# Five adaLN groups moved between the turns behind the output projections, and another order of steps around FFN down

### Which function is being tuned?

```python
for l in range(DEPTH):
    mod = c_act @ w_ada[l] + b_ada[l]
    sh_m, sc_m, g_m, sh_f, sc_f, g_f = jnp.split(mod, 6, axis=-1)
    h = modulate(rms_norm(x, norm_mix_g[l]), sh_m, sc_m)
    proj = h @ w_in[l]
    ...
    y = jnp.concatenate([rms_norm(y_ssm, out_norm_ssm_g[l]),
                         rms_norm(y_attn, out_norm_attn_g[l])], axis=-1) @ w_out[l]
    x = x + g_m[:, None, :] * y
    h = modulate(rms_norm(x, norm_ffn_g[l]), sh_f, sc_f)
    f = dense_swiglu(h, ...) if l % 2 == 0 else moe_swiglu(h, ...)
    x = x + g_f[:, None, :] * f
return rms_norm(x, final_norm_g)
```

### Which lines change?

Of the fourteen groups in the dense FFN nine stand in the gate/up loop, and none in the down loop. Two groups of layer 0's FFN gate and one of layer 1 stand between or right behind the two turns after layer 0's output projection, and the last two groups (layer 1's FFN gate) between the turns after layer 1's. The wait for the `TP` copy behind each `tp_round` goes to the next use of the bank. The last two units of FFN down are computed for token tile 0 first, then for tile 1. The last SwiGLU product of gate/up is made behind the first split of the down loop. `W1` is transposed in four halves instead of two rounds, at four places. Offsets of some buffers change so that these orders are free of overlaps.

```diff
-        FFN_MODS = MODS[10:]
+        GAP_MODS = (MODS[10:13], MODS[22:])
+        FFN_MODS = MODS[13:22]
-        GU_MODS = (0, 1, 2, 3, 5, 6, 7, 8)
-        DOWN_MODS = (0, 1, 3, 4, 6, 7)
+        GU_MODS = (0, 1, 2, 4, 5, 7, 8, 9, 10)
...
+            for mod in GAP_MODS[l][:2]:
+                stream_mod(*mod)
...
+                    if g == 0:
+                        stream_mod(*GAP_MODS[0][2])
...
-                    if n in DOWN_MODS:
-                        stream_mod(*FFN_MODS[len(GU_MODS) + DOWN_MODS.index(n)])
...
# ScalarE, FFN down
-                    high_down(0)
-                    silu(GG - 1)
                     for n in range(GG):
-                        if n:
-                            high_down(n)
-                        act.wait_ge(gu_out, GG if n == 0 else n + 1)
-                        if n >= 2:
-                            act.wait_ge(e_free, SPLITS + 4 * GG + 2 * n - 2)
+                        high_down(n)
+                        act.wait_ge(gu_out, n + 1)
+                        act.wait_ge(e_free, SPLITS + 4 * GG + max(2 * n - 2, 0))
                         nc.scalar.copy(a_hi[:, n % 2], a_T[:, 2 * n:2 * n + 2, :]).then_inc(a_high, 1)
-                        if n - 1 in DOWN_MODS:
-                            mod_copy(*FFN_MODS[len(GU_MODS) + DOWN_MODS.index(n - 1)])
+                        if n == 0:
+                            silu(GG - 1)
+                            mod_copy(*FFN_MODS[-1])
                         if n >= GG - 2:
                             tp_copy(1, n - (GG - 2), 4)
-                    w1_copy(2)
-                    w1_copy(3)
+                    act.wait_ge(e_free, SPLITS + 4 * GG + 2 * (GG - 1))
+                    w1_copy_half(2)
+                    A(head_rs[:, 0:1], head_ss[:, 0:1], ACT.Sqrt)
...
# VectorE, behind FFN down
+                    dve.wait_ge(down_psum, 1)
+                    dve.wait_ge(e_free, SPLITS + 4 * GG + 2 * (GG - 1))
+                    link(add_down(0, 0))
+                    add_down(0, 1).then_inc(x_updated, 1)
+                    dve.wait_ge(e_free, U0 + SPLITS)
+                    link(add_down(1, 0))
+                    dve.wait_ge(cw_ready, 2 * (LCH + 1))
+                    norm_tile(2, 0)
+                    add_down(1, 1).then_inc(x_updated, 1)
+                    norm_tile(2, 1)
...
# TensorE, entry of layer 1
-                turn(2 * l)
+                if l == 0:
+                    turn(0)
+                else:
+                    turn_tile(2, 0)
+                    pe.wait_ge(x_updated, 4)
+                    w1_half(4)
+                    turn_tile(2, 1)
...
                 project_u(0)
+                if l:
+                    pe.wait_ge(w1_out, 5)
+                    w1_half(5)
                 project_u(1)
...
# TensorE, behind the output projection
-                turn(2 * l + 1)
+                turn_tile(2 * l + 1, 0)
+                for mod in GAP_MODS[l][:2]:
+                    mod_quarters(*mod)
+                turn_tile(2 * l + 1, 1)
                 if l == 0:
                     pe.sem_inc(e_free, SPLITS - 2)
+                    mod_join(*GAP_MODS[0][0])
+                    mod_join(*GAP_MODS[0][1])
+                    mod_quarters(*GAP_MODS[0][2])
...
# TensorE, FFN down
+                    for n in range(GG - 1):
                         pe.wait_ge(a_split, n + 1)
+                        for f in (2 * n, 2 * n + 1):
+                            pe.wait_ge(e_low, 4 * GG + f + 1)
+                            down(f, 0)
+                            if f == 0:
+                                pe.wait_ge(mod_taken, 10 + 2 + len(GU_MODS))
+                            down(f, 1).then_inc(e_free, 1)
-                        if n in (GG - 3, GG - 2):
-                            tp_round(1, n - (GG - 3), 4)
-                            pe.wait_ge(tp_out, 3 + n - (GG - 3))
-                    pe.wait_ge(mod_taken, 24)
-                    w1_round(2)
-                    pe.wait_ge(w1_out, 3)
-                    w1_round(3)
+                        if n == 0:
+                            mod_join(*FFN_MODS[-1])
+                        if n == GG - 3:
+                            pe.wait_ge(mod_taken, 22)
+                            tp_round(1, 0, 4)
+                        if n == GG - 2:
+                            pe.wait_ge(tp_out, 3)
+                            tp_round(1, 1, 4)
+                            pe.wait_ge(gu_out, GG)
+                            w1_half(2)
+                    pe.wait_ge(a_split, GG)
+                    pe.wait_ge(e_low, 6 * GG)
+                    down(FT - 2, 0)
+                    down(FT - 1, 0).then_inc(down_psum, 1)
+                    down(FT - 2, 1)
+                    down(FT - 1, 1).then_inc(e_free, 2)
+                    pe.wait_ge(tp_out, 4)
+                    w1_half(3)
...
             ins.then_inc(logits, 1)
+            for mod in GAP_MODS[1]:
+                mod_join(*mod)
```

More of the change, by code:

```diff
@@ L128, in build @@
         s_den = place("s_den", [P, TT, HEADS])
-        yT = place("yT", [P, 2 * UT, T], offset=r_split)
+        yT = place("yT", [P, 2 * UT, T], offset=r_split + 16384)
         U = place("U", [P, PAIRS, NSC], offset=r_blk + 28672)
[L132 to L135, removed]
+        sig = place("sig", [P, UT, T], offset=r_split + 24576)
+        qT = place("qT", [P, HPK, T], offset=r_split + 28672)
+        kz = place("kz", [P, KVH, T], offset=r_split)
+        vt = place("vt", [P, 3, P], offset=r_split + 2048)
         r_chain = region(2048)
         chain_t = place("chain_t", [P, 2, 256], offset=r_chain)
-        resid = place("resid", [P, 2, 512], offset=r_split + 20480)
+        resid = place("resid", [P, 2, 512], offset=r_split + 4096)
+        down_out = place("down_out", [P, 2, 512], offset=r_split + 24576)
         b_pow = place("b_pow", [P, 2, PAIRS, LCH, 32], offset=r_tab)
@@ L142, in build @@
         c_pow = [[place(f"c_pow{l}_{i}", [P, 2, 256],
-                        offset=r_split + 20480 + 2048 * i if l == 0 else
+                        offset=r_split + 4096 + 2048 * i if l == 0 else
                         r_tab + 24576 + 2048 * i if i < 4 else r_xn + 2048 * (i - 4))
@@ L148, in build @@
         skip_d = chain_t[0:32].rearrange("p m (q n) -> p (m q) n", n=32)
-        W1 = place("W1", [P, PAIRS, 2, P], offset=r_split)
+        W1 = place("W1", [P, PAIRS, 2, P], offset=r_split + 16384)
         cos_t = place("cos_t", [P, PAIRS, NSC], offset=r_tab + 16384)
@@ L158, in build @@
         z_im = place("z_im", [P, PAIRS, NSC], offset=r_xn + 4096)
-        s_re = place("s_re", [P, PAIRS, NSC], offset=r_split + 20480)
-        s_im = place("s_im", [P, PAIRS, NSC], offset=r_split + 24576)
+        s_re = place("s_re", [P, PAIRS, NSC], offset=r_split + 4096)
+        s_im = place("s_im", [P, PAIRS, NSC], offset=r_split + 8192)
         sc = xn[:, :, :].rearrange("p t (h n) -> p t h n", h=HEADS)
@@ L223, in mod_bank, with join_bank @@
                 return (0, 1, 6, 7)[m] if m < 4 else 6
-            return m % 2 if m < 10 + len(GU_MODS) else 2 + m % 2
+            return {12: 6, 21: 4}.get(m, m % 2)
+        def join_bank(m):
+            return {22: 1, 23: 5}.get(m, mod_bank(m))
         def project_bank(l, n):
@@ L361, in chunk @@
             return slot(n, stream[n][1])
-        assert PER_JOB % SLOTS == 0 and UPJ % SPLITS == 0 and 4 * GG % SPLITS == 0 and len(FFN_MODS) == len(GU_MODS) + len(DOWN_MODS)
+        assert PER_JOB % SLOTS == 0 and UPJ % SPLITS == 0 and 4 * GG % SPLITS == 0 and len(FFN_MODS) == len(GU_MODS)
         turns = PER_JOB // SLOTS
@@ L649, in norm @@
                         act.wait_ge(cw_ready, 2 * (LCH + 1))
+                        if t:
+                            w1_copy_half(3)
                     A(xn[:, t, :], xs[:, t, :], ACT.Square, accum_out=sq_sum[:, t:t + 1]).then_inc(squares, 1)
@@ L678, in w1_copy, with w1_copy_half @@
                 ins.then_inc(w1_out, 1)
+            def w1_copy_half(half):
+                act.wait_ge(w1_psum, half + 1)
+                bank = (2, 4, 0, 0)[half - 2]
+                q = 4 * (half - 2)
+                nc.scalar.copy(W1[:, q:q + 4].rearrange("p q m s -> p (q m s)"),
+                               ps[:, bank:bank + 2, :].rearrange("p b n -> p (b n)")).then_inc(w1_out, 1)
             def tp_copy(l, r, bank):
@@ L710, in _ @@
                 modulate(2 * l)
+                if l:
+                    w1_copy_half(4)
+                    w1_copy_half(5)
                 def gelu(u):
@@ L757, in _ @@
                 norm(2 * l + 1)
+                for mod in GAP_MODS[l][:2]:
+                    mod_copy(*mod)
                 if l == 0:
@@ L771, in _ @@
                                        hT[:, 4 * half:4 * half + 4, :]).then_inc(hT_high, 1)
+                    mod_copy(*GAP_MODS[0][2])
                     def silu(g):
@@ L904, in take @@
                 dve.wait_ge(mod_joined, m + 1)
```

(87 more changed lines are left out.)

### Where does the old version spend its time?

The page is one execution under the profiler, slowest core; times in us unless marked ns, Lnnn a source line. Parts: engine busy times, 40 slices in busy tenths (PEclk is TensorE's granted clock), DMA queues, the critical chain, the costliest instruction groups (busy, mean ns, idle before and its releaser), DMA issues.

```text
span 1580.6 us, 24637 instructions
## 1 busy us (share of the span) xinstructions
PE 1478.1 (94%) x9068; PEld 1185.0 (75%) x9068; DVE 1220.7 (77%) x1381; ACT 951.1 (60%) x1074; POOL 177.9 (11%) x166
## 2 busy tenths in 40 slices
PE   4998799999879969999999999999999999999796
PEld 1766589887658558878878888878878888887584
DVE  7934654434226469999999999999999999999997
ACT  3123343333321238878878878878878878877584
POOL 2300199002000010000000000000000000004500
PEclk9999899999989969999999999999999999999999
DMA  9684577859602339999999999999999999999891
GB/s 359 210 298 139 180 250 260 291 203 356 214 28 85 104 120 359 393 349 378 397 355 381 396 351 383 395 354 381 395 356 377 394 356 375 393 361 376 308 372 66
DMA packets 221347, 477.98 MB, mean 302 GB/s; under 512 B 7873, under 2 KB 40801, under 8 KB 221281
## 3 DMA queue, kind: packets, MB, share of 16 engines
q1 hardware_dynamic: 216336, 460.39, 80.3%
q0 software_dynamic: 4656, 16.27, 2.6%
q10 hardware_dynamic: 288, 0.41, 0.1%
HBM read 470.22 MB, written 6.83 MB: 302 GB/s over the span
## 4 chain that ended last, share of the span: by engine, by line
PE 86%; DVE 7%; issue 2%; DMA 2%; ACT 2%; SPq 1%; DVEq 0%; ACTq 0%
PE ps L1704 12%; PE ps L1706 12%; PE ps L1705 12%; PE ps L1719 6%; PE ps L1721 6%; PE ps L1720 6%; PE ps L1522 4%; PE ps L1589 3%; PE ps L1591 3%; PE ps L1593 3%; PE ps L1333 3%; PE ps L1420 2%; DVE w_lo L1276 2%; PE ps L1613 2%; PE ps L1732 1%
## 5 line engine op out<-in xcount | busy, mean ns | idle before, releaser
L1276 DVE TENSOR_TENSOR w_lo<-ring,w_hi 128x1024 fp32r<-128x1024 f32 x672 | 824.3, 1249 | 57.5 <-ACT w_hi L842 25.3
L842 ACT CAST w_hi<-ring 128x1024 fp32r<-128x1024 f32 x672 | 706.0, 1054 | 201.3 <-PE ps L1706 125.1
L1704 PE MATMUL ps<-w_hi,hg_hi 128*128 128x512 f32 x896 | 354.0, 395 | 14.7 <-DVE w_lo L1276 12.7
L1706 PE MATMUL ps<-w_lo,hg_hi 128*128 128x512 f32 x896 | 349.4, 390 | 0.0
L1705 PE MATMUL ps<-w_hi,hg_lo 128*128 128x512 f32 x896 | 348.9, 389 | 0.0
L1704 PEld LDWEIGHTS ps<-w_hi,hg_hi 128*128 128x128 f32 x896 | 168.3, 188 | 52.9 <-DVE w_lo L1276 17.5
L1706 PEld LDWEIGHTS ps<-w_lo,hg_hi 128*128 128x128 f32 x896 | 168.2, 188 | 35.8
L1705 PEld LDWEIGHTS ps<-w_hi,hg_lo 128*128 128x128 f32 x896 | 168.4, 188 | 33.6
L1719 PE MATMUL ps<-w_hi,eT_hi 128*128 128x512 f32 x448 | 178.6, 399 | 5.3 <-DVE w_lo L1276 5.2
L1721 PE MATMUL ps<-w_lo,eT_hi 128*128 128x512 f32 x448 | 174.8, 390 | 0.0
L1720 PE MATMUL ps<-w_hi,eT_lo 128*128 128x512 f32 x448 | 174.6, 390 | 0.0
(11 more groups left out here) (320 smaller groups left out, 1659.1 us busy)
## 6 DMA issues: line engine op xcount, KB each, us to landing
ring<-moe_gate_dram SPq DMA_DIRECT2D x112, 1024.0 KB, 9.2
ring<-moe_up_dram SPq DMA_DIRECT2D x112, 1024.0 KB, 9.0
ring<-moe_down_dram SPq DMA_DIRECT2D x112, 1024.0 KB, 6.5
ring<-w_ada_dram SPq DMA_DIRECT2D x48, 1024.0 KB, 8.0
ring<-w_gate_dram SPq DMA_DIRECT2D x11, 1024.0 KB, 8.8
ring<-w_up_dram SPq DMA_DIRECT2D x11, 1024.0 KB, 5.6
ring<-w_down_dram SPq DMA_DIRECT2D x11, 1024.0 KB, 9.5
ring<-w_in_dram SPq DMA_DIRECT2D x10, 1024.0 KB, 10.3
```

Of the source, the lines that this page charges most:

```text
L842: nc.scalar.copy(w_hi[(U0 + u) % SPLITS][:], ring[:, n % SLOTS, UNIT * (u % 2):UNIT * (u % 2) + UNIT]).then_inc(e_high, 1)
L1276: TTo(w_lo[(U0 + u) % SPLITS][:], ring[:, n % SLOTS, UNIT * (u % 2):UNIT * (u % 2) + UNIT], w_hi[(U0 + u) % SPLITS][:].bitcast(F32), ALU.s ...
L1704: M(bank, hg_hi[:, kk, :], hi[:, part], start=(kk == 0), stop=False)
L1706: ins = M(bank, hg_hi[:, kk, :], lo[:, part], start=False, stop=(kk == KC - 1))
```

### What were the times without the change?

| | |
|---|---|
| median time | 1584.8 us |
| profiled execution, its own time | 1582.48 us |
| its span | 1580.6 us |
| PE busy | 1478.1 us (94%) |
| DVE busy | 1220.7 us (77%) |
| ACT busy | 951.1 us (60%) |
| chain that ended last, on PE | 86% |
| DMA, mean over the span | 302 GB/s |

### Did it help?

The edit saved 2.1% of the run time.

The changed kernel takes 1550.56 us (median of four executions, 1550.19 to 1551.21), against 1584.57 us for the kernel before beside it (1583.71 to 1585.47): 34.0 us less, ratio 0.9785 with a 95% interval of 0.9773 to 0.9798.

What follows compares the result with a forecast made beforehand. TensorE was taken to bound the kernel at FFN down, with weights arriving ahead of its matmuls. The terms summed as 1584.8 - 26.9 - 9.5 + 1 + 1.3 = 1550.7; predicted 1551 us, range 1544 to 1560.

Steps and rivals of the forecast that it cites:

- The six groups out of down: FFN down loop: six adaLN groups leave it, each costing TensorE 2.64 us in quarters and join; -15.8 us.
- The start of down: Down's start: split and SiLU swapped, wait -3.0 us; gate/up's last group there, +2.6; first turn no longer slow, -2.9.
- The two waits for the TP copy: Down loop: both waits move behind a turn, -5.8 us; slow matmuls after them go, estimated at -3.
- The entry of layer 1: End of down to second turn: about 7.3 us instead of 16.8, -9.5 us; +1 for the half round behind project_u.
- The moved groups: Gap behind layer 0's output projection: two groups' quarters free, third's join +0.8 us, late weights perhaps 0.5; layer 1's gap fits two.
- the ring loses its lead: Gate/up: at only 253 GB/s, 174 us instead of 151, empty ring at experts 20 more: 1594 us; slower overall: 0.03.

### Why was the prediction right, and where a step was not?

The main cause of the 34.0 us is that TensorE, which bounds the dense FFN's down loop, lost both work and waits there: from the end of gate/up to the end of down it takes 73.6 us instead of 101.6. Work that stood in its chain went to places where it had been idle. About half of the gain is the groups' move: with the fourteen groups back in their old places and all else changed, the kernel took 1566.4 us, 15.8 more. The rest is the new order of steps, which alone gave 19.5 us against the kernel before. The forecast of 1551 us met 1550.6, with one reason wrong and one step missed. That it met it so closely is partly luck: the groups brought 1.8 us more than forecast and the entry of layer 1 brought 1.8 less.

**The six groups out of down: right, and sized too low.** The forecast took the six adaLN groups (slices of the product with `w_ada`) that left the down loop at 2.64 us each, 15.8 us, from a join of 0.79 and quarters of 1.85 us. In the kernel before they cost 17.6 us: eight turns with six groups took 61.3 us, and eight turns without a group take 43.6. The matmuls right behind the quarters and the join are slower, which the price left out. With the fourteen groups back in their old places the kernel took 15.8 us more. That this is the number forecast is chance: in its trace the stretch is 15.7 us longer, the six groups' 17.5 less about 1.2 at the start of down, where a wait of 1.5 us stands in place of a join and quarters of 2.6, and less 0.8 for a join that stands in down only after the change.

**The start of down: right in size, wrong in its reason.** The forecast said that TensorE's 3.0 us wait for the first split of the SwiGLU product goes because this split and the last SiLU change places, and counted the last group of gate/up as an extra 2.6 us in that place. With only the old order put back there, the kernel took 1549.3 us, no slower than the change's 1550.6: a join and a group's quarters fill 2.6 of the 3.0 us whatever the order. Without the group the new order leaves a wait of 1.5 us. The sum of the terms, -3.0 + 2.6, was right all the same, since wait or work fills the same time. What counts there is the matmuls behind it: the first turn of down took 8.4 us at a granted clock of 0.66 before, and 5.7 us at 1.00 after.

**The two waits for the TP copy: right.** TensorE waited twice for ScalarE to copy the scan tables `TP` out of PSUM. Forecast were -5.8 for these waits and about -3 for the slow matmuls behind them. With the two waits alone put back the kernel took 1559.7 us, 9.1 more, of which 5.8 are the waits. The second part is not the same in every execution: with the groups moved but these waits kept, both turns behind them ran at a clock of 1.00 in the traced execution, the fastest of four and 5.3 us under their median, while before the change they ran at 0.77 and 0.79. The Trainium skill, "TensorE: Matmul & The Clock Gate", section "HAM oscillation — how this bites in real kernels", describes a loop in which TensorE waits for a DMA, longer than the 2.9 us here, and the matmuls behind the wait run at half the clock. The trace of the kernel with the waits put back agrees, though its waits are shorter (matmuls 0.43 us apart instead of 0.23); the trace of the kernel that kept them with the groups moved doesn't, so that the slow part behind a 2.9 us wait is a risk here and not a constant.

**The entry of layer 1: right in its mechanism, mis-sized.** The term was -9.5 us, from the second turn starting 7.3 us behind the end of down instead of 16.8. It started 9.2 us behind it, and the stretch to the first projection shrank from 18.7 to 11.0 us, -7.7. The step missed was a copy of `W1`, which is transposed in four halves: ScalarE waits for tile 1's last residual sum first and only then copies the second of the four, whose PSUM banks the turn of tile 0 needs; the square of tile 1 stands behind the copy too. TensorE waited 4.7 us for it. With the copy alone moved ahead of that wait, the second turn started 7.3 us behind the end of down, as forecast; the kernel took 1547.3 us, of which the trace gives 1.8 us to this stretch. With the whole entry in the old order it took 1554.7 us, 4.1 more than the change; its trace has the entry 6.0 us longer, less about 2 for two halves that left down and the projection. In that trace a table load of 1.28 us stands on the chain ahead of the Sqrt; the change takes it off by an earlier Sqrt. The Trainium skill, "ScalarE: Activation LUTs", section "What ACT_TABLE_LOAD costs", has 1283 ns for the load, which this trace confirms, and a drain of about 1380 ns with it, which it doesn't: the instruction before ended at 422.85 us and the Sqrt began at 424.16.

**The moved groups: right in sum, with the parts otherwise.** Forecast +1.3 us: nothing for the quarters put into TensorE's idle time, 0.8 for the third group's join and 0.5 for late weights. In the traces the gap behind layer 0 grew by 1.1 and gate/up by 0.4; the gap behind layer 1 shrank by 1.2 and the experts grew by 1.0. These four also make 1.3, but the join is not among them: gate/up still holds eight joins, and the one more stands in the down loop. The quarters between the turns were free: the second turn started 5.64 us behind the first residual sum before and after. TensorE waited 2.7 us for the third group's second chunk, inside a wait of 4.4 us for the split of `hT` that was there before. Gate/up started 2.4 us behind the start of that split, where it was 1.4, so the late weights cost about 1 us instead of 0.5. The fear that the ring loses its lead did not come true: gate/up moved 301 GB/s against 277 before and took 151.7 us against 151.3.

**The sum.** The terms add up to -34.1 us and the medians differ by 34.0. The parts are not as close: down gave 1.1 us more than forecast, although it also holds the join of 0.8, and the entry 1.8 less. The spans of the two traces differ by only 31.6 us, as the unchanged head took 2.3 us longer in the trace after, at a lower granted clock; without it the stages sum to -33.9.

### What carries over to other kernels?

Where one engine bounds a stretch, look for its idle time elsewhere on the chain and move independent work there: the quarters of two groups, 3.7 us, fitted into a wait of 4.46 us and cost nothing. Price a wait of TensorE as the wait and, separately, the slower matmuls that may follow, and put a wait for a buffer at its next use, not behind its last one. Two remedies for one wait don't add up: undo each alone before both get the credit. When an engine serves two chains in program order, ask for every copy which wait it stands behind.

### What did the runs show of the hardware?

The same wait of 2.9 us, at the same two places in the program, was followed by a turn at a granted clock of 0.77 and 0.79 in the kernel before, and by 0.77 and 0.80 in the changed kernel with only these waits put back. In the one traced execution of the kernel with the groups moved alone, the fastest of its four, it was followed by 1.00 both times. A wait of 3.0 us ahead of down was followed by 0.66; a wait of 1.5 us there, seen once, by 1.00.

The unchanged stretch from 45 to 60 us ran at a different granted clock in different executions, with TensorE busy for about 14.4 us in each. At 1.00 (three traces) the last residual sums of layer 0's mixer began at 175.5 to 175.7 us, at 0.87 to 0.89 (three) at 176.5 to 177.4, and at 0.78 and 0.79 (two) at 178.2 and 177.9. What decides the clock was not tried; it sets how finely two single traces can be compared.
